# Hybrid decoder block: later loads, another split of the second norm, another order at the end

**Trace summary.** How to read it: one execution, slowest core, us unless ns; L and a number is a source line. 1 busy time by engine, 2 the same in 40 slices (tenths; PEclk the granted TensorE clock), 3 DMA queues, 4 the chain that set the end, 5 groups by cost and what they waited for, 6 DMA issues and landing times.

```text
span 1078.5 us, 15320 instructions; the slowest of 8 cores (1069.0 to 1078.5 us)
## 1 busy us (share of the span) xinstructions
PE 967.5 (90%) x5476; PEld 453.7 (42%) x5571; DVE 588.3 (55%) x849; ACT 372.5 (35%) x574; POOL 201.4 (19%) x266
## 2 busy tenths in 40 slices
PE   0569978989999999999898889999999999999993
PEld 0335433434444444444333344444444444444452
DVE  1036785568587877878778642234222243354456
ACT  4287553454445454545233411100111100233232
POOL 2000211212121212122456310000100001213301
PEclk9699998989999999999999999999999999999997
DMA  9960456686821303042802232210522203010112
GB/s 186 220 172 1 64 101 93 87 130 107 267 40 20 47 13 56 6 59 36 131 10 28 51 59 40 40 20 1 88 40 40 40 1 55 14 79 1 79 79 79
DMA packets 43498, 72.25 MB, mean 67 GB/s; under 512 B 19472, under 2 KB 21776, under 8 KB 40352
## 3 DMA queue, kind: packets, MB, share of 16 engines
q0 software_dynamic: 20448, 45.36, 27.1%
q1 hardware_dynamic: 22976, 25.91, 8.0%
HBM read 108.15 MB, written 8.45 MB: 108 GB/s over the span
## 4 chain that ended last, share of the span: by engine, by line
PE 78%; DMA 6%; DVE 5%; issue 4%; ACT 4%; POOL 2%; DVEq 0%; ACTq 0%; POOLq 0%
PE psum L584 29%; PE psum L953 27%; PE psum L966 14%; DMA wadaB<-w_ada_l 5%; PE psum L736 3%; PE psum L900 2%; PE psum L712 2%; POOL acc L892 1%; DMA ws<-w_out_l 1%; PE psum L468 1%; DVE h L917 1%; DVE h L485 1%; DVE xres L984 1%; DVE rs L473 1%; ACT xn L493 1%
## 5 line engine op out<-in xcount | busy, mean ns | idle before, releaser
L584 PE MATMUL psum<-h,ws 128*128 128x512 bf16 (+1 forms) x1696 | 363.1, 365 | 20.4 <-issue 5.2
L953 PE MATMUL psum<-h,fws 128*128 128x512 bf16 x1380 | 307.6, 382 | 10.3 <-DVE xres L906 5.6
L584 PEld LDWEIGHTS psum<-h,ws 128*128 128x128 bf16 x1744 | 161.8, 98 | 193.1 <-issue 41.3
L953 PEld LDWEIGHTS psum<-h,fws 128*128 128x128 bf16 x1408 | 138.3, 98 | 179.6 <-issue 17.4
L961 DVE TENSOR_TENSOR mg<-psum,sg 128x512 bf16<-128x512 f32 x88 | 59.9, 689 | 195.4 <-PE psum L953 195.4
L958 ACT ACTIVATE sg<-psum 128x512 bf16<-128x512 f32 x88 | 52.5, 597 | 318.6 <-PE psum L953 306.0
L966 PE MATMUL psum<-mg,fwo 128*128 128x512 bf16 (+1 forms) x747 | 152.4, 363 | 5.8 <-DVE mg L961 3.3
L761 DVE RECIPROCAL rden<-rden 128x256 f32<-128x256 f32 x64 | 111.9, 1748 | 16.2 <-ACT rden L759 15.7
L973 DVE SCALAR_TENSOR_TENSOR xres<-psum,modc,xres 128x512 f32<-128x512 f32 (+1 forms) x104 | 73.5, 709 | 82.2 <-PE psum L966 80.7
L966 PEld LDWEIGHTS psum<-mg,fwo 128*128 128x128 bf16 x760 | 74.1, 98 | 83.9 <-issue 6.8
L775 POOL TENSOR_TENSOR mg<-nrm,cv 128x256 bf16<-128x256 f32 x64 | 52.0, 816 | 262.6 <-DVE cv L681 170.0
(11 more groups left out here) (84 smaller groups left out, 663.1 us busy)
## 6 DMA issues: line engine op xcount, KB each, us to landing
ws<-w_in_l POOLq DMA_DIRECT2D x50, 256.0 KB, 4.9
fws<-w_fi_l POOLq DMA_DIRECT2D x44, 256.0 KB, 4.7
xres<-xtok SPq DMA_DIRECT2D x8, 1024.0 KB, 11.0
wadaB<-w_ada_l POOLq DMA_DIRECT2D x8, 1024.0 KB, 13.0
xres<-xt SPq DMA_DIRECT2D x8, 1024.0 KB, 18.9
out<-xres SPq DMA_DIRECT2D x12, 512.0 KB, 2.7
fwo<-w_fo_l POOLq DMA_DIRECT2D x22, 256.0 KB, 5.7
wadaA<-w_ada_l POOLq DMA_DIRECT2D x4, 512.0 KB, 19.5
```

The lines of the kernel that those rows point to most:

```text
L584: P.op("pe", [lambda e, k=k: e.matmul(bank(b)[:, 0:n], lhsT=WS[s * 1024 + k * 128, s * 1024 + (k + 1) * 128], rhs=hk(k, col, n), start=(k ...
L953: P.op("pe", [lambda e, k=k, w=w, wo=wo, b=b: e.matmul(bank(b), lhsT=w[wo + k * 128, wo + (k + 1) * 128], rhs=hk(k, 128 + tt * 512, 512), ...
```

**Old kernel.**

| what | value |
|---|---|
| time, median of 3 runs | 1080.26 us (1079.46 to 1082.6) |
| profiled execution: its own time | 1080.09 us |
| profiled execution: span of the slowest core | 1078.5 us |
| spans of the 8 cores | 1069.0 to 1078.5 us |
| TensorE matmul busy (PE) | 967.5 us, 90% |
| VectorE busy (DVE) | 588.3 us, 55% |
| ScalarE busy (ACT) | 372.5 us, 35% |
| GpSimd busy (POOL) | 201.4 us, 19% |
| granted TensorE clock, mean of core 0 | 0.971 |
| DMA, mean over the span | 67 GB/s |

**Computes.**

```python
mod = (silu(c) @ w_ada + b_ada)                  # (B, 6*D), one set per sequence
sh1, sc1, ga1, sh2, sc2, ga2 = split(mod, 6)
h = rms_norm(x, g_mix) * (1 + sc1) + sh1
z = h @ w_in + b_in                              # 1024 -> 6400
q, k, v, conv_b, conv_c, conv_x, gate_a, gate_c = split(z)
attn = sliding_window_sink_attention(q, k, v, sinks)      # window 128
conv = conv_b * causal_depthwise_conv(conv_c * conv_x, conv_w)
x = x + ga1 * ((sigmoid(gate_a) * attn + sigmoid(gate_c) * conv) @ w_out)
h = rms_norm(x, g_ffn) * (1 + sc2) + sh2
g, u = split(h @ w_ffn_in)                       # 1024 -> 2 * 2816
x = x + ga2 * ((silu(g) * u) @ w_ffn_out)
out = rms_norm(x, g_final)
```

**Modification.** Six things change. The four late `w_ada` vectors are loaded in quarters, one at every third step, over chunks 1 to 3 (`load_wada(..., only=...)`), each released by the last ScalarE instruction recorded so far, and `mods_rows` no longer loads; `mrow` moves into the space of `xres`. The channel-major `xt` is loaded in eighths over chunks 4 and 5. The second norm's affine goes from DVE to ACT. Tile 1's first norm puts half of its squares and all of its scaling on DVE; those of tiles 2 and 3 use three ACT squares and one DVE square. The FFN starts with four column pairs per tile instead of three, and in the last group the first pair of the next tile stands ahead of this tile's output. The closing products of the first half of tile 3 come after the second half's output and are shared by ACT, POOL and DVE. The scheduler now adds `lat` to an instruction's earliest start.

```diff
@@ schedule
-                u.start = max(u.start, r)
+                u.start = max(u.start, r + u.lat)
@@ build_program
-    MROW = buf("mrow", A_MG + 12288, 1024, F32)
+    MROW = buf("mrow", A_X, 1024, F32)
@@ prep
-            stats(X, tt * 4096, 4, 1 + 4 * tt, XN)
+            stats(X, tt * 4096, 4, 1 + 4 * tt, XN, ("act", "dve") if tt == 1 else ("act", "act", "act", "dve"))
             roots(1 + 4 * tt, 4)
-            scale(X, tt * 4096, 4, 1 + 4 * tt, XN, ("act", "dve", "act", "dve"))
+            scale(X, tt * 4096, 4, 1 + 4 * tt, XN, ("dve",) * 4 if tt == 1 else ("dve", "act", "dve", "dve"))
@@ mods_rows
-            load_wada(v, WA[1], 2, after=(marks[-1],))
@@ loop over the chunks
-                if c == 3 and i < 4:
-                    load_x(i, xt_d, after=(marks[-1],))
-                if c in (1, 2) and i == 2:
-                    mods_rows(2 * (c - 1), (3, 4, 2, 5)[2 * (c - 1)])
-                if c in (1, 2) and i == 14:
-                    mods_rows(2 * (c - 1) + 1, (3, 4, 2, 5)[2 * (c - 1) + 1])
+                at = (c - 1) * n + i
+                if c in (1, 2, 3):
+                    m, r = divmod(at - 1, 19)
+                    if 0 <= m < 4 and r % 3 == 0 and r < 12:
+                        load_wada((3, 4, 2, 5)[m], WA[1], 4, after=(P.last["act"],), only=r // 3)
+                    if 0 <= m < 4 and r == 15:
+                        mods_rows(m, (3, 4, 2, 5)[m])
+                if c in (4, 5) and i % 6 == 2 and i < 24:
+                    load_x((c - 4) * 2 + i // 12, xt_d, after=(P.last["act"],), only=i // 6 % 2)
@@ second_norm
-            affine(128 + 512 * tt, 512, A2.t, MODC[24, 32], [A2.iv(), MODC.iv(24, 32)])
+            for k in range(8):
+                iv = H.iv(k * NTH + 128 + 512 * tt, k * NTH + 640 + 512 * tt)
+                P.op("act", lambda e, k=k: e.activation(out=hk(k, 128 + 512 * tt, 512), in_=hk(k, 128 + 512 * tt, 512), func=AF.Identity,
+                                                        bias=MODC[24 + k, 25 + k], scale=A2[k, k + 1]),
+                     reads=[iv, A2.iv(), MODC.iv(24, 32)], writes=[iv], cost=act_us(512))
@@ finish_tile
-        def finish_tile(tt, lo, n, i):
+        def finish_tile(tt, lo, n, i, on_dve=()):
             ro = (i % 2) * 1024
-            rstd_of((ACC, (i % 2) * 512), n, (RS, ro))
+            P.prio = pos[0] + (5 if n == 512 else 0)
+            rstd_of((ACC, (i % 2) * 512), n, (RS, ro), 1.5 if n == 512 else 0.0)
+            P.prio = pos[0] + (14 if n == 512 else 1)
...
+                if n == 512 or co in on_dve:
+                    P.op("dve", ... scalar_tensor_tensor as before ...)
+                else:
+                    P.op("act", ... X = X * g_final, activation Copy ..., prio=P.prio - 8)
+                    P.op("pool", ... X = X * rs, tensor_tensor ...)
@@ FFN
-        for z in range(6):
+        for z in range(8):
             load_f(z)
...
-                for j in range(3):
+                for j in range(4):
                     step_pos(2)
                     ff_in(j, j, tt)
@@ last group
-            tiles = [(tt, 0, 512) for tt in range(4)] if not last else [(0, 0, 512), (1, 0, 512), (2, 0, 512), (3, 0, 256), (3, 256, 256)]
-            for i, (tt, lo, n) in enumerate(tiles):
-                if last and lo == 0:
-                    for jl, j in enumerate(js):
-                        step_pos(2)
-                        ff_in(j, jl, tt)
-                for co in range(8):
-                    step_pos()
-                    ff_out(nj, tt, co, lo, n)
-                    if last:
-                        square_add(tt, co, lo, n, (i % 2) * 512, "pool" if i < len(tiles) - 1 else "dve")
...
+                    if last:
+                        square_add(tt, co, lo, n, (i % 2) * 512, "pool" if not end or co in (1, 2) else "dve")
+                if last and n == 512:
                     finish_tile(tt, lo, n, i)
...
+            in_of(0, js)
+            for tt in range(1, 4):
+                in_of(tt, js[:1])
+                out_of(tt - 1, tt - 1, 0, 512, every, False)
+                in_of(tt, js[1:])
+            out_of(3, 3, 0, 256, every, False)
+            out_of(4, 3, 256, 256, every, True)
+            finish_tile(3, 0, 256, 3, (6, 7))
+            finish_tile(3, 256, 256, 4, every)
```

More of the change, by code:

```diff
@@ L40, in __init__ @@
         self.sem_prev = {}
+        self.last = {}
     def _touch(self, space, lo, hi):
@@ L115, in op @@
         o.deps.pop(o.idx, None)
+        self.last[eng] = o
         self.ops.append(o)
@@ L403, in build_program, with load_x @@
         P.op("pool", lambda e: e.dma_start(out=IDENT.t[:], in_=msk_d[:, 896:1024]), writes=[IDENT.iv()], dma="d_id", cost=0.6, nbytes=65536)
-        def load_x(tt, src, after=()):
+        def load_x(tt, src, after=(), only=None):
             last = None
-            for q in range(2):
+            for q in range(2) if only is None else (only,):
                 a = tt * 4096 + q * 2048
@@ L414, in build_program, with load_wada @@
         P.op("sp", lambda e: e.dma_start(out=XH.t[:], in_=xhalo_d), writes=[XH.iv()], dma="d_xh", cost=0.1, nbytes=524288)
-        def load_wada(v, st, parts=4, after=()):
+        def load_wada(v, st, parts=4, after=(), only=None):
             w = 8192 // parts
             out = []
-            for q in range(parts):
+            for q in range(parts) if only is None else (only,):
                 out.append(P.op("pool", lambda e, q=q: e.dma_start(out=st[q * w, (q + 1) * w], in_=wada_d[v, :, q * w:(q + 1) * w]),
@@ L463, in build_program, with rstd_of @@
         P.op("act", lambda e: e.activation(out=ESINK.t[:], in_=cst(O_SINK, 8), func=AF.Exp), reads=[cst_iv], writes=[ESINK.iv()], cost=1.5)
-        def rstd_of(total, n, sd):
+        def rstd_of(total, n, sd, slack=1.5):
             b = nb()
             P.op("pe", [lambda e: e.matmul(bank(b)[:, 0:n], lhsT=ONESF.t[:], rhs=total[0][total[1], total[1] + n], start=True, stop=True)],
-                 reads=[ONESF.iv(), total[0].iv(total[1], total[1] + n)], writes=[pv_(b)], cost=4 * n / 2400 + 0.2)
+                 reads=[ONESF.iv(), total[0].iv(total[1], total[1] + n)], writes=[pv_(b)], cost=4 * n / 2400 + 0.2, lat=slack)
             d, o = sd
@@ L488, in affine, with stats @@
                      cost=dve_us(n, 4))
-        def stats(src, a, nblk, s0, out):
+        def stats(src, a, nblk, s0, out, engs=("act",)):
             for i in range(nblk):
+                if engs[i % len(engs)] == "dve":
+                    P.op("dve", lambda e, i=i: e.scalar_tensor_tensor(out=out[i * 1024, (i + 1) * 1024], in0=src[a + i * 1024, a + (i + 1) * 1024],
+                                                                      scalar=1.0, in1=src[a + i * 1024, a + (i + 1) * 1024], op0=ALU.mult,
+                                                                      op1=ALU.mult, accum_out=SS[s0 + i, s0 + i + 1]),
+                         reads=[src.iv(a + i * 1024, a + (i + 1) * 1024)],
+                         writes=[out.iv(i * 1024, (i + 1) * 1024), SS.iv(s0 + i, s0 + i + 1)], cost=1.3)
+                    continue
                 P.op("act", lambda e, i=i: e.activation(out=out[i * 1024, (i + 1) * 1024], in_=src[a + i * 1024, a + (i + 1) * 1024],
@@ L535, in turn @@
                                                                             scalar2=MODC[k, k + 1], op0=ALU.mult, op1=ALU.add),
-                             cost=dve_us(n, 1, True), **io)
+                             cost=0.1 + n * 0.00073, **io)
         def prep(tt):
-            stats(X, tt * 4096, 4, 1 + 4 * tt, XN)
+            stats(X, tt * 4096, 4, 1 + 4 * tt, XN, ("act", "dve") if tt == 1 else ("act", "act", "act", "dve"))
             roots(1 + 4 * tt, 4)
-            scale(X, tt * 4096, 4, 1 + 4 * tt, XN, ("act", "dve", "act", "dve"))
+            scale(X, tt * 4096, 4, 1 + 4 * tt, XN, ("dve",) * 4 if tt == 1 else ("dve", "act", "dve", "dve"))
         def turned(tt):
@@ L567, in build_program @@
         turn(XN0, 4, 128, (4, 5, 6, 7), ("dve", "act"))
-        turn(XNH, 1, 0, None, ("act", "dve"))
+        turn(XNH, 1, 0, None, ("dve",))
         uses = {zi: 4 for zi in range(NZ + 8)}
@@ L977, in build_program @@
         outs = []
-        def finish_tile(tt, lo, n, i):
+        def finish_tile(tt, lo, n, i, on_dve=()):
             ro = (i % 2) * 1024
-            rstd_of((ACC, (i % 2) * 512), n, (RS, ro))
+            P.prio = pos[0] + (5 if n == 512 else 0)
+            rstd_of((ACC, (i % 2) * 512), n, (RS, ro), 1.5 if n == 512 else 0.0)
+            P.prio = pos[0] + (14 if n == 512 else 1)
             for co in range(8):
                 a0, a1 = xi(tt, co, lo, n)
-                P.op("dve", lambda e, co=co, a0=a0, a1=a1: e.scalar_tensor_tensor(
-                        out=X[a0, a1], in0=X[a0, a1], scalar=cst(O_GFIN + co), in1=RS[ro + n, ro + 2 * n], op0=ALU.mult, op1=ALU.mult),
```

(42 more changed lines are left out.)

**Estimate beforehand.** TensorE, busy 967.5 of 1078.5 us, was taken to bound the kernel, with gains only from its idle time or lower clock. Terms 8 + 7 + 4 + 2 = 21 us off 1080.3 gave about 1060 us, range 1048 to 1074.

**Outcome.** Run time went down by 2.4%.

The changed kernel takes 1056.24 us (median of 4 runs, 1055.73 to 1056.61), beside 1081.43 us (1079.46 to 1085.09) for the kernel before on the same chip: a ratio of 0.9761 with a 95% interval of 0.9737 to 0.9786, or about 25 us less.

A forecast was written before the change was run, and what follows sets the result against it.

The forecast's parts named there:

- the reordered last third: Last third of the FFN: the new order adds little, since TensorE is hardly idle there; no term in the sum.
- Late loads: Chunks 1 and 2, 160 to 300 us: spread quarters and later token reload recover half the idle time, part of clock loss: 8 us.
- Second norm: 560 to 660 us: affine moved from VectorE to ScalarE, fourth FFN column pair filling waits, takes back 7 of 12 us.
- the strongest danger: ScalarE's affine ahead of PSUM-releasing copies, and spread loads delaying weight tiles, take back 21 us, add 5: 1085 us; slower 0.06.
- The tail: After 1060 us: deferring and sharing the first half's closing products shortens the 8.6 us wait for the last sum of squares: about 4 us.
- Preparation: 54 to 81 us, ScalarE busy 23.1 of 27 us, TensorE idle 8.4: moving tile 1 to VectorE gives about 2 us.

**Why the prediction was right, and where its sum was right by luck.**

The prediction was 1060 us, from four terms of 8 + 7 + 4 + 2 = 21 us; the kernel took 1056.24 us, 25 us less than before. Measured by stretches, as medians over the 8 cores, the four terms came to 12.8, 7.7, 1.3 and nothing, and a part that the sum left out, the reordered last third, gave 4.5. So the total is near because terms that were too small and too large offset each other.

**Main cause.** The rows of the four late modulation vectors were asked for at the very step that started their loads of 4 MB each. The projections stood behind the rows and did not start until the vector had landed; from 153.8 to 164.1 us, in chunk 1, TensorE had only attention steps to run, with waits of up to 1.3 us between them, and its clock fell to half (1.2 GHz) until about 169 us. With these loads alone put back, the changed kernel took 1072.95 us instead of 1056.24: 16.7 us, of 25 in all. (The parts undone one by one add up to about 34 us, so they are not independent: with these loads the changed kernel's chunks 1 to 4 take 229.4 us, longer than the 224.6 before.) With the loads as big and as early as before, but the rows computed 11 to 13 steps later, it took 1053 to 1054 us. So the distance between load and use did it, and the spreading is not needed. That the projections were held by the PSUM banks, which are dealt in program order and of which the rows take two, is argued from the code and from a wait in the trace before (a projection waits for the copy that empties the rows' bank); the banks were not tried by themselves.

**Late loads, forecast 8 us.** The place was right, and the size on core 0 (chunks 1 to 4 went from 224.7 to 216.8 us); on the median core it was 12.8 us (224.6 to 211.8). The step that failed is its reason, that the halves arrive "close together" and that quarters spread over three chunks cure it: the run with unspread halves and later use was as fast. And the term was not independent: alone undone, it costs twice the forecast.

**Second norm, forecast 7 us.** Right: 7.7 us on the median core, 10.4 on core 0. The prediction made VectorE the pace-setter and the affine's move to ScalarE the relief, with a fourth pair of FFN columns to fill what waits were left. With the affine alone back on VectorE, 2.8 us of that stretch came back, and with three pairs alone 4.6: the filler was the larger part. On ScalarE the affine takes 0.80 us a tile, against 0.52 on VectorE, so the work moved did not shrink but found idle time. What the prediction named as the strongest danger did not come: with four pairs core 0 shows no wait of TensorE for the affine, and with three pairs alone one of 3.4 us; nor does core 0's TensorE wait for a weight tile in chunks 1 to 4 with the loads spread.

The Trainium skill, page "ScalarE: Activation LUTs", section "What ACT_TABLE_LOAD costs", says that each per-partition pointer operand adds about 93 ns to an activation. The trace agrees: at the same size the affine, with scale and bias as pointers, takes 0.80 us, the eviction of q, with the bias alone, 0.69, and the SiLU, with neither, 0.60.

**The tail, forecast 4 us; the reordered last third, forecast "little".** Here two errors cancelled. From the last SiLU to the end the kernel went from 33.9 to 32.6 us, only 1.3 less: the wait for the last sum of squares shrank from 8.6 to 4.5 us, but two roots, two reciprocals and all products with them now stand behind the last output, and that last piece, from the last eviction of the FFN output on, grew from 11.5 to 16.0 us. The reorder gave 4.5 us (138.3 to 133.8 us), because a pair of the next tile fills the 4.1 us that TensorE stood idle between a tile's last input product and its output (2.2 us of them recorded as waits for VectorE's product, 1.9 with no cause named). With the old order and the old end both put back, the kernel took 1064.6 us (the middle one of three times), and 4.5 of the microseconds that came back lay before the last SiLU. TensorE was busy for 97% of that stretch before (133.5 of 138.2 us), which the prediction called hardly idle; the 4.1 us were in the rest.

**Preparation, forecast 2 us.** Not seen: chunk 0 takes 79.1 us before and 79.7 after on the median core, and the start ahead of it 54.9 and 54.1, while it differs by 3 to 4 us between the cores of one run. ScalarE's load fell from 23.1 to 18.2 us between 54 and 81 us, but TensorE's idle time stayed (8.4 and 8.6 us): it had waited behind ScalarE's squares of x and for its values (3.4 + 2.2 us) and now waits for ScalarE's keys, values and exponentials (1.6 + 2.6 + 1.9 us), and the clock of that stretch is 0.87 instead of 0.94. No run tried the old preparation by itself.

**What the forecast did not see.** In the changed kernel VectorE takes the fourth vector's reduction in its order at a place where the vector has not come back from DRAM on some cores: core 0 waits 5.2 us there, TensorE then 4.3 us, and 6.8 us at half clock follow. With the reduction alone placed further back in VectorE's order, chunk 4 fell from as much as 55.4 to 48.1 us on every core, but the time stayed at 1055.15 us.

**What to carry to other kernels.**

When buffers or PSUM banks are dealt in program order, an instruction that waits for a late load can hold up everything dealt behind it: emit the load early and its use late, and look in the timeline for a long run of ready work that starts right after the wait. A recorded wait of 1.6 us can hide 10 us and more, because the engine fills the time with thin work; compare stretches between landmarks, not idle time alone. And undo parts one at a time, since a right total can be made of wrong terms.

**What the runs showed of the hardware that was not expected.**

TensorE's clock can fall without a long idle piece. Before, on core 0, it dropped in chunk 1 at 158.5 us by the trace's clock records, after 5 us of short attention matmuls with waits of 1.0 to 1.3 us, and stayed at half for 10.2 us, as it did on the seven other cores. After the change chunks 1 to 3 have no such stretch on any core, and their clock is 1.00 (2.4 GHz).

Reading one small vector back from DRAM takes a time that varies by core and by vector: in the changed kernel 16 KB, read element by element, landed in 4.9 to 12.0 us on core 0 and in 4.4 to 6.9 us on core 1. With the old 4 MB loads and the rows computed later it took up to 21.8 us (core 2). That the larger transfers beside it are the reason is not shown. The Trainium skill, page "DMA: Bandwidth & Descriptors", section "Rules for kernel authors", says that a DMA whose last dimension is not contiguous becomes one descriptor per element. The trace agrees: from 170 to 174 us, where core 0 of the changed kernel reads one vector of 4096 elements, it counts 4112 packets under 512 B.
